# Order of VectorE and ScalarE work in the second FFN iterations and around the first down products

### What is the reference?

```python
def rmsnorm(x, g):
    xf = x.astype(jnp.float32)
    xf = xf * lax.rsqrt(jnp.mean(xf * xf, axis=-1, keepdims=True) + EPS)
    return xf.astype(x.dtype) * g

def swiglu(h, w_gate, w_up, w_down):
    return (jax.nn.silu(h @ w_gate) * (h @ w_up)) @ w_down
...
    for l in range(DEPTH):
        h = h + 0.5 * swiglu(rmsnorm(h, ffn1_norm[l]), ffn1_w_gate[l], ffn1_w_up[l], ffn1_w_down[l])
        ...  # l = 0: pooling mixer; l = 1: latent attention
        h = h + 0.5 * swiglu(rmsnorm(h, ffn2_norm[l]), ffn2_w_gate[l], ffn2_w_up[l], ffn2_w_down[l])
        if l == N_A - 1:
            shared = mla_shared_kv(rmsnorm(h, kv_in_norm), w_dkv, kv_latent_norm, w_uk, w_uv, cos, sin)
    ...
        hf = rms_norm(x, ffn_norm_g[l]) @ w_ffn_in[l]
        gt, up = jnp.split(hf, 2, axis=-1)
        x = x + (jax.nn.silu(gt) * up) @ w_ffn_out[l]
```

### What does the change do?

In the second iteration of part 0, ScalarE does copy c6 and block 4 before the weights of turns 2 and 6, and in FFNs 0 and 1 VectorE takes the sums u22 ahead of both gates; the low half of the previous iteration's hidden values moves into the making of block 7 (block 4 in FFNs 2 to 4). At the first down group of part 0, VectorE takes the weight sums behind the four evictions instead of ahead of the first. At the end of parts 0 to 2, ScalarE holds one weight back until after the first copy of the next part. In FFN 2 the latent norm moves from turn 4 to turn 1 of the first iteration of part 1, and the root for it ahead of the down products of part 0.

```diff
--- before.py
+++ after.py
@@ -1295,7 +1295,7 @@
                     high(u + 3 + RING, f"{st}:0:u2.1")
                 return f"{st}:0"
 
-            def gating(f, part, it, before):
+            def gating(f, part, it, before, kept_back=None):
 
                 st = f"gu{f}{part}"
                 aH = hidden[f][0]
@@ -1316,29 +1316,33 @@
                     fn(nc.scalar.activation(t2[:, :, h * TH:(h + 1) * TH], t1[:, :, h * TH:(h + 1) * TH], ACT.Silu),
                        f"{st}:{it}:silu{h}")
 
-                for i, p in enumerate(turns(part, it)):
+                order = turns(part, it)
+                ready = 0
+                for i, p in enumerate(order):
                     if p == 1:
                         copy(0, "x", 1, "c1", *([before + ":a"] if reads else []))
+                        if kept_back:
+                            after(*kept_back)
                     elif p == 5:
                         copy(1, "y", 5, "c5", *([before + ":u221"] if reads else []))
                     elif p == 6:
                         copy(2, "x", 6, "c6", *([before + ":b"] if reads else []))
+                        if part == 0 and f < 2:
+                            block47(f, 4)
                     if p == 7:
                         silu(1)
                     elif p == 4:
                         silu(0)
                     if p == 4 and it == PAIRS[part] - 1:
                         hidden_high(f, f"{st}:{it}")
-                    high(u + i + RING, f"{st}:{it}:{p}.1")
+                    if not (part == 0 and p == 2):
+                        for j in range(ready, i + 1):
+                            high(u + j + RING, f"{st}:{it}:{order[j]}.1")
+                        ready = i + 1
                     if p == 1 and before:
                         hidden_high(f, before)
                     if part == 0 and p == 5:
                         block47(f, 7 if f < 2 else 4)
-                    if part == 0 and p == 6 and f < 2:
-                        block47(f, 4)
-                    if f == 2 and (part, it, p) == (1, 0, 3):
-                        on_dve("var:kv")
-                        fn(nc.scalar.activation(sd[:, :], var[:, :], ACT.Abs_reciprocal_sqrt), "sd:kv")
                 return f"{st}:{it}"
 
             def hidden_high(f, name):
@@ -1351,14 +1355,18 @@
             def ffn(f, own_gain, p=None, gain=None):
 
                 T = ftok(f)
+                kept_back = None
                 for part, n in enumerate(PAIRS):
                     before = None
                     for it in range(n):
                         if part == it == 0:
                             before = first_gating(f, own_gain)
                         else:
-                            before = gating(f, part, it, before)
+                            before = gating(f, part, it, before, None if it else kept_back)
                     st = f"dn{f}{part}"
+                    if f == 2 and part == 0:
+                        on_dve("var:kv")
+                        fn(nc.scalar.activation(sd[:, :], var[:, :], ACT.Abs_reciprocal_sqrt), "sd:kv")
                     for dg in range(2):
                         steps = down_steps(n, dg, part)
                         for js in steps[:-1]:
@@ -1366,6 +1374,9 @@
                         if part == len(PAIRS) - 1 and p:
                             for k in range(4 * dg, 4 * dg + 4):
                                 (prep_blocks(k) if p == "final" else prep(p, k, gain, T))
+                        if dg and part < len(PAIRS) - 1:
+                            kept_back = st, 2 * n - 1, f"{st}:{KD - 1}"
+                            continue
                         for j in steps[-1]:
                             after(st, dg * n + j, f"{st}:{4 * dg + 3}")
 
@@ -1722,12 +1733,14 @@
                 do(V.scalar_tensor_tensor(bL[:, XI[6], k, :], sixes[f][:, k, :], -1.0,
                                           f32(bH[:, XI[6], k, :]), ALU.mult, ALU.subtract), f"x6:f{f}:{k}")
 
-            def mix47(f, n, gain):
+            def mix47(f, n, gain, before=None):
 
                 bH, bL = (t[:, XI[n], :, :] for t in blocks[f])
                 own()
                 for k in range(KP):
                     (sum7 if n == 7 else sum4)(f, k, gain)
+                if before:
+                    hidden_low(f, before)
                 for k in range(KP):
                     on_act(f"x{n}h:f{f}:{k}")
                     do(V.scalar_tensor_tensor(bL[:, k, :], mixes[f][:, k, :], -1.0, f32(bH[:, k, :]),
@@ -1866,6 +1879,20 @@
                     own()
                     do(V.tensor_tensor(t, t, r[:, h:h + 1, :].broadcast_to([P, 2, TH]), ALU.mult), f"{name}:g{h}")
 
+                def second_gate():
+
+                    on_pe(f"{name}:3.1")
+                    on_act(f"{name}:c6")
+                    do(V.tensor_tensor(t1[:, :, TH:T], y, kept[:, 2, :, 0:TH], ALU.add), f"rd:{name}:y", f"{name}:b")
+                    gate(1)
+
+                def first_gate():
+
+                    on_pe(f"{name}:2.1")
+                    on_act(f"{name}:c1")
+                    do(V.tensor_tensor(t1[:, :, 0:TH], z, kept[:, 0, :, 0:TH], ALU.add), f"rd:{name}:z", f"{name}:a")
+                    gate(0)
+
                 for i, p in enumerate(turns(part, it)):
                     done = f"{name}:{p}.1"
                     if p == 1 and before and (part or it > 1):
@@ -1879,26 +1906,23 @@
                         for j in range(2):
                             on_pe(f"{name}:7.{j}")
                             do(V.tensor_tensor(m[:, j, TH:T], x[:, j, :], kept[:, 1, j, 0:TH], ALU.add), f"{name}:u22{j}")
+                        if part == 0 and f < 2:
+                            second_gate()
+                            first_gate()
                     sums(u + i + RING, done)
                     if part == 0 and p == 1:
                         lows(u + i + RING)
                     if part == 0 and p == 5:
                         lows(u + i + RING)
                         if f < 2:
-                            mix47(f, 7, gain)
-                        mix47(f, 4, gain)
-                    if p == 3:
-                        on_pe(done)
-                        on_act(f"{name}:c6")
-                        do(V.tensor_tensor(t1[:, :, TH:T], y, kept[:, 2, :, 0:TH], ALU.add), f"rd:{name}:y", f"{name}:b")
-                        gate(1)
-                        if part == 0:
-                            hidden_low(f, before)
-                    elif p == 2:
-                        on_pe(done)
-                        on_act(f"{name}:c1")
-                        do(V.tensor_tensor(t1[:, :, 0:TH], z, kept[:, 0, :, 0:TH], ALU.add), f"rd:{name}:z", f"{name}:a")
-                        gate(0)
+                            mix47(f, 7, gain, before)
+                            mix47(f, 4, gain)
+                        else:
+                            mix47(f, 4, gain, before)
+                    if p == 3 and (part or f > 1):
+                        second_gate()
+                    elif p == 2 and (part or f > 1):
+                        first_gate()
                     elif p == 4:
                         if part == len(PAIRS) - 1:
                             for hh in (1, 0):
@@ -1913,7 +1937,7 @@
                         lows(u + i + RING)
                     if f == 2 and (part, it, p) == (0, 1, 4):
                         latent_scales("kv", RKV, T1)
-                    if f == 2 and (part, it, p) == (1, 0, 4):
+                    if f == 2 and (part, it, p) == (1, 0, 1):
                         latent_rsqrt("kv", T1)
                         own()
                         for k in range(KKV):
@@ -1938,7 +1962,7 @@
                         name = f"{st}:{d}"
                         dg = d // 4
                         steps = down_steps(n, dg, part)
-                        if d % 4 == 0:
+                        if d % 4 == 0 and (part or dg):
                             for js in steps[:-1]:
                                 after(st, dg * n + js[0], f"{st}:u{dg * n + js[0]}")
                         on_pe(name)
@@ -1953,6 +1977,9 @@
                                                       like(norm(f), T), ALU.mult, ALU.mult), "rd:" + name)
                             own()
                             do(V.tensor_tensor(hd, hd, m[:, d % 2, 0:T], ALU.add))
+                        if d == 3 and not part:
+                            for js in steps[:-1]:
+                                after(st, js[0], f"{st}:u{js[0]}")
                         if d % 4 == 3:
                             for j in steps[-1]:
                                 after(st, dg * n + j, f"{st}:{4 * dg + 3}")
```

### What did one profiled run look like?

How to read it: one execution, slowest core, us unless ns; L and a number is a source line. 1 busy time by engine, 2 the same in 40 slices (tenths; PEclk the granted TensorE clock), 3 DMA queues, 4 the chain that set the end, 5 groups by cost and what they waited for, 6 DMA issues and landing times. The chain is left out here.

```text
span 2523.5 us, 40087 instructions
## 1 busy us (share of the span) xinstructions
PE 2450.9 (97%) x16270; PEld 2223.2 (88%) x16270; DVE 1561.3 (62%) x2120; ACT 1435.5 (57%) x1891; POOL 383.4 (15%) x397
## 2 busy tenths in 40 slices
PE   7999999999999999999999999999989999999999
PEld 6999999999999899897688998967767888989988
DVE  7666656667566767665566566643995323665764
ACT  7447466455467565477565564745664645645643
POOL 1001010110111111111001110111764111101101
PEclk9999999999999999999999999999999999999999
DMA  7657593675686685698036776975435888567766
GB/s 203 154 154 189 146 225 77 160 199 133 154 213 162 149 210 141 167 219 199 10 84 162 181 174 161 226 168 124 109 92 129 183 190 195 131 157 185 174 165 155
DMA packets 245030, 404.35 MB, mean 160 GB/s; under 512 B 12384, under 2 KB 170720, under 8 KB 244848
## 3 DMA queue, kind: packets, MB, share of 16 engines
q0 software_dynamic: 47808, 174.08, 37.4%
q1 hardware_dynamic: 197040, 227.72, 28.1%
HBM read 225.60 MB, written 2.10 MB: 90 GB/s over the span
## 5 line engine op out<-in xcount | busy, mean ns | idle before, releaser
L791 PE MATMUL ps<-xbH,wH 128*128 128x256 f32 (+1 forms) x2800 | 790.4, 282 | 22.3 <-DVE m L1881 11.0
L791 PE MATMUL ps<-xbL,wH 128*128 128x256 f32 (+1 forms) x2800 | 787.9, 281 | 0.0
L791 PE MATMUL ps<-xbH,wL 128*128 128x256 f32 (+1 forms) x2800 | 787.9, 281 | 0.0
L603 POOL DMA_DIRECT2D wL<-raw x332 | 286.2, 862 | 2106.8 <-ACT wL L1188 2078.0
L791 PEld LDWEIGHTS ps<-xbH,wH 128*128 128x128 f32 x2800 | 528.7, 189 | 26.9 <-issue 13.4
L791 PEld LDWEIGHTS ps<-xbH,wL 128*128 128x128 f32 x2800 | 529.1, 189 | 0.0
L791 PEld LDWEIGHTS ps<-xbL,wH 128*128 128x128 f32 x2800 | 528.2, 189 | 0.4
L1184 ACT ACTIVATE wH<-wS 128x1024 fp32r<-128x1024 f32 x200 | 212.4, 1062 | 533.4 <-DVE wS L1650 512.9
L1188 ACT ACTIVATE wL<-raw 128x1024 fp32r<-128x1024 f32 x332 | 350.4, 1055 | 226.2 <-PE ps L667 171.1
L1189 ACT ACTIVATE wH<-raw 128x1024 fp32r<-128x1024 f32 x375 | 393.1, 1048 | 77.0 <-PE ps L667 64.3
L667 PE MATMUL ps<-aH,wH 128*128 128x264 f32 (+1 forms) x1232 | 352.1, 332 | 10.3 <-DVE m L1952 10.1
(11 more groups left out here) (293 smaller groups left out, 3316.6 us busy)
## 6 DMA issues: line engine op xcount, KB each, us to landing
wL<-raw POOLq DMA_DIRECT2D x332, 512.0 KB, 5.6
raw<-in_ffn_w_gate SPq DMA_DIRECT2D x88, 512.0 KB, 5.1
raw<-in_ffn_w_up SPq DMA_DIRECT2D x88, 512.0 KB, 5.9
raw<-in_ffn_w_down SPq DMA_DIRECT2D x88, 512.0 KB, 5.5
raw<-in_w_in SPq DMA_DIRECT2D x56, 512.0 KB, 3.9
raw<-in_w_ffn_in SPq DMA_DIRECT2D x44, 512.0 KB, 5.3
raw<-in_w_ffn_out SPq DMA_DIRECT2D x22, 512.0 KB, 5.2
raw<-in_w_o SPq DMA_DIRECT2D x12, 512.0 KB, 5.2
```

Of the source, the lines that this page charges most:

```text
L603: nc.gpsimd.dma_start(wL[:, u % RING, :], raw[:, UNITS[u].raw % RAW, :], accum_op=ALU.add).then_inc(lo_in[u % RING], 16)
L791: ins = nc.tensor.matmul(ps[:, 2 * s + j, 0:TH], lhs, rhs, start=p in (1, 5, 2) and k == q == 0, stop=p in (2, 3, 4) and k == KP - 1 and q ...
```

### How fast was the old version?

| | |
|---|---|
| median of 3 runs | 2531.16 us |
| the three runs | 2520.65, 2531.16, 2531.39 us |
| span of the profiled execution | 2523.5 us (the profile gives no other time of it) |
| mean granted TensorE clock | 0.989 |
| PE busy | 2450.9 us, 97% |
| PEld (weight load) busy | 2223.2 us, 88% |
| DVE (VectorE) busy | 1561.3 us, 62% |
| ACT (ScalarE) busy | 1435.5 us, 57% |
| mean DMA rate | 160 GB/s |

### Did it help?

Run time went down by 1.5%.

| | before | after |
|---|---|---|
| median | 2531.27 us (4 runs, 2520.65 to 2533.95) | 2490.83 us (4 runs, 2488.23 to 2499.83) |
| ratio, 95% interval | | 0.9853 [0.9833, 0.9874] |
| profiled execution: time, span | not given, 2523.5 us | 2490.05, 2488.1 us |
| mean granted TensorE clock in it | 0.989 | 0.996 |
| PE busy | 2450.9 us | 2438.3 us |

The account below looks back on a forecast made before the run. TensorE, busy in 97% of the span, bounds the kernel, so only its stops matter: 10 + 10 + 2 = 22 us, less about 3 us of new waits, some 19 us; 2510 us forecast, range 2499 to 2523.

Parts of the forecast that it names:

- the weight sums moved behind the first evictions: Last three FFNs: first eviction stood behind a sum that waited 7.98 us for its DMA; moved, it stops nobody: 10 us.
- the new order of the second iterations: First two FFNs: turn 4 and u22 come earlier, the later-split down weight limits it: about 5 us each, 10 us.
- the held-back weight and the latent norm: Waits for a copy of an x bank, one of 2.6 us in the third FFN: may return 2 us.
- 3 us of new waits: Deduction for waits the change adds, places not named: about 3 us off the 22 us sum.
- strongest way to the other side: Late down weights in FFNs 1 and 2, late sums delaying second weights at boundaries: 2536 us; chance of slower 0.06.

Follow-up runs that it names:

- second trace: Each kernel run once more, unchanged, for another trace: the kernel before 2532.46 us, the changed kernel 2503.92 us (one run each).

### Why was the prediction wrong?

The forecast was 2510 us, 19 us less than the times before; measured were 2490.8 us, 40 us less than the median beside it. The direction was right and so were the places; the size was not. The step that failed is the price of a stop: the sum priced each stop of TensorE by its idle time and had no term for the 1.2 GHz clock behind it. Two of its other terms had the wrong size, one too large and one too small.

**The main cause of the measured outcome** is that TensorE, which is busy in 97% of the span, stands still less: span less busy time fell from 72.6 to 49.8 us, and in a second trace of each kernel from 73.0 to 50.4 us. The largest share of it is the weight sums: put back ahead of the first evictions in the changed kernel, they bring 13.5 us of stops back (63.3 us) and the time to 2519.1 us. Behind those stops came 1.2 GHz clock, which the change took away with them.

- *For the weight sums moved behind the first evictions the prediction gave 10 us.* The mechanism was right and the stops were sized right: three stops of 3.2 to 3.6 us in FFNs 2 to 4 are gone. What failed is that the sum counted idle time alone. Behind each of these stops TensorE ran at 1.2 GHz for a while, and behind the third it did 15 matmuls in 6 us where it does 28 at full clock. By the clock records and the matmuls that fall into them, half of that time counted as lost, this was 6.3 us over the three (4.6 us in the second trace); nothing in the prediction had this term, though the granted clock of these stretches in the profile before (0.52 to 0.78) shows it. With this move alone in the kernel before, FFNs 2 to 4 took 15.5 to 17.4 us less from the second iteration of part 0 to the start of part 1.
- *For the new order of the second iterations it gave 5 us in each of FFNs 0 and 1, 10 us.* Turn 4 was forecast near 57.2 us and came at 56.84; the down products were forecast at 62.5 us and came at 63.60. The later down weight was foreseen as the new wait, and that is what TensorE waits for (3.6 and 2.3 us); its DMA took 6.9 us where 5.6 were forecast. The term was too large: the stops in these places fell by 5.5 us over the two FFNs (12.2 to 6.7), and from the second iteration of part 0 to the start of part 1 they take 7.0 us less together (7.2 between the second traces). The clock falls behind the new wait, 0.63 in the next 4.4 us of FFN 0, as it fell behind the old one (0.61 in the 4.7 us behind it). Taken out of the changed kernel, this part costs 5.2 us of stops and 12 us (2503.1 us, not clear of the spread). Alone it returned nothing (2531.9 us): stops of 4.4 and 4.1 us before the down products of FFNs 0 and 1 took the place of the old ones, and those at the first evictions, where the sums still stood, grew from 10.1 to 13.5 us.
- *For the held-back weight and the latent norm it gave 2 us.* By share this term failed most. The prediction took one wait of 2.6 us out of a row of ten and left the rest. Nine of the row's ten stops lie some 6 us behind the start of a part, one in each of the last three parts of FFNs 2 to 4, where the copy of the first bank stood behind a weight that waited for VectorE; all ten were 6.3 us, and after the change the row has two, 0.9 us. Without this part the changed kernel has 9.7 us more stops and takes 2516.1 us, 12 us more than the run of the changed kernel beside it; alone it took 14 us off. Of these times some is the draw of the runs (below); the stops are not. What the weight and the norm give apart from each other was not tried.
- *Less 3 us of new waits.* Two such waits came, before the first down products of FFN 2 (0.7 us; 2.0 in the second trace, with low clock behind it) and of FFN 3 (0.9 and 0.5 us), together 1.7 and 2.5 us. On the other side the parts lean on one another: the stops that the three return alone are 0.5, 8.0 and 6.7 us, 15 us together, and all three at once 22.8 us. Alone, two of them are seen to hand part of their gain to the next wait in line: the new order to the first evictions, and the moved sums to the copy (6.3 to 8.2 us).
- *The strongest way to the other side was sums that come too late for the next part and down weights behind a full queue, 2536 us.* It did not happen: the sum behind the evictions starts at 844.9 us in FFN 2 without a wait, TensorE has no wait for it, and the down weights landed 6.9 and 5.9 us after their issue.

That the stops fell by 22.8 us where the sum had 19 is in part luck: 10 us for FFNs 0 and 1 was too much by 4.5 us of stops, and 2 us for the held-back weight and the norm too little by at least 3.4.

Not all of the 40 us is the program's. The spans can be taken apart. Half of the time in which TensorE is busy within a record of 1.2 GHz is counted as lost; what is left of the busy time goes with the pace of the matmuls, which differs from run to run (see the last section).

| us | before, after: first traces | before, after: second traces |
|---|---|---|
| span | 2523.5, 2488.1 | 2530.5, 2502.0 |
| stops | 72.6, 49.8 | 73.0, 50.4 |
| busy time lost at 1.2 GHz (estimate from the clock records) | 23.8, 8.7 | 19.7, 14.2 |
| busy time without that | 2427.1, 2429.7 | 2437.8, 2437.4 |

In each pair the gain is stops and clock: 22.8 and 15.1 of the 35.4 us between the first traces (the last row takes 2.6 back), 22.6 and 5.5 of the 28.5 us between the second. The stops are the program's. Of the clock, what lay behind the three stops at the first evictions is too, 6.3 and 4.6 us. Not explained are the spells of low clock in the second block ahead of its FFN, whose code the change leaves alone: both traces of the kernel before have five there, those of the changed kernel two and three, 6.0 and 3.8 us less by the same count. The last row tells why a single comparison can mislead: two traces of the same program differ in it by 10.7 and 7.7 us.

### What carries over to other kernels?

When one engine is busy almost throughout, price a stop of it by the stop and by the clock behind it: take the granted clock of the next few microseconds into the sum, since busy time does not show it. Read a row of many short waits as a whole before the longest of them alone: here nine small ones had one cause, an instruction in the wrong place of one engine's program, and the row gave back 5.4 us of stops, as much as the new order returned in place of the two stops of 5 us (5.5 us), for which five times as much had been forecast. And when small reorderings are judged one by one, a part may show nothing only because the next wait in line takes what it returned; the runs that take one part out of the full change tell its worth there. Compare their stops as well as their times: the times of one program moved by 13 us with the same stops.

### What did the runs show of the hardware?

**Two paces of the same matmul stream at full clock.** The 256-column matmuls with a weight load each start 113.3 or 117.8 ns apart, for whole stretches, at a granted clock of 1.00. In the kernel before, in FFN 3 (two stretches of 5 us, ahead of and behind a stop of 0.47 us for the copy):

```profile
1454.50:1459.50 5.00, 5.00 (x46) 5.00 (x45) 4.72 (x7) 0.61 (x1) 0.00 (x0) 1.00 0.00 0
1460.60:1465.60 5.00, 5.00 (x43) 5.00 (x44) 0.61 (x1) 5.00 (x7) 1.72 (x2) 1.00 1.07 295
```

46 matmuls against 43. Over the ten traces of this study, in FFNs 2 to 4, the faster pace gave way to the slower one 15 times within a run of turns, each time at a stop of TensorE of 0.3 to 2.6 us, and four times where turns begin behind down products; the slower gave way to the faster 17 times where turns begin behind down products and twice elsewhere. Which starts bring the faster pace changes from run to run. Over the 210 turns of three FFNs the difference of 4.5 ns amounts to 23 us at most (210 x 24 x 4.5 ns); 88 and 185 turns at the slower pace in two traces of the same program are 10 us apart. What sets the pace is open; that the stop causes the fall was not tried by itself, and the second trace of the changed kernel runs 203 turns at the slower pace with no stop over 0.2 us among them. The Trainium skill, "TensorE: Matmul & The Clock Gate", section "Wait — 56ns, not 53.3ns?", gives the columns over the clock and about 2.5 ns more, by which 109 ns would be the estimate for 256 columns; neither pace is that, and the measured ones decide.

**The clock falls behind short stops as well.** Behind the stop of 2.3 us before the down products of FFN 1 in the changed kernel, the granted clock was 0.64 (us, PE, PEld, DVE, ACT, POOL, granted clock, DMA share, GB/s):

```profile
450.00:453.30 3.30, 1.07 (x9) 0.85 (x7) 1.99 (x3) 3.30 (x5) 0.99 (x2) 1.00 1.09 225
453.30:458.00 4.70, 4.67 (x26) 4.70 (x27) 1.96 (x2) 3.52 (x5) 0.86 (x1) 0.64 1.10 193
```

There the clock was still 1.00 in the stop itself and fell once TensorE had started again, so the whole of the spell was paid in work.

Such a stop does not always have the low clock behind it. In the two traces of the kernel before, the same stop of 2.57 us in FFN 2 was followed by these stretches, the first trace at full clock, the second with 25 matmuls where the first did 38:

```profile
897.60:902.00 4.40, 4.40 (x38) 4.40 (x39) 1.93 (x3) 4.11 (x6) 1.72 (x2) 1.00 0.47 90
897.10:901.50 4.40, 4.40 (x25) 4.40 (x26) 0.53 (x1) 4.03 (x5) 1.72 (x2) 0.61 0.50 95
```
